# Modulated rows in natural column order, and stationary operands read with a stride of eight columns

### Which function is being tuned?

```python
u = modulate(rmsnorm(h, norm2), sh2, sc2)          # u: 256 x 1024
...
t = u.reshape(-1, d)
grp_logits = t @ w_grp + b_grp                     # 4 groups
exp_logits = (t @ w_exp + b_exp).reshape(n_tok, N_GROUPS, EXPERTS_PER_GROUP)
... # top group, top 2 experts in it, their gates
for gi in range(N_GROUPS):
    hid = silu(einsum('td,edf->tef', t, w1[gi])) * einsum('td,edf->tef', t, w3[gi])
    hid = hid * gate[:, gi, :, None]
    out = out + einsum('tef,efd->td', hid, w2[gi])
```

### Which lines change?

`modulate` writes `u_tm` in natural column order from contiguous inputs. The order that the weights ask for is now made by the view `u_every`, in which block k is every eighth column from k on. The router's transposes and the matmuls of `gather` take their stationary operand from this view, with a stride of eight columns (32 bytes). The counts of instructions and all other operands stay.

```diff
+        u_every = u_tm[:, :, :].rearrange("p q (j k) -> p q k j", k=KT)
...
-                tile_to_feature_major(u_tm, q)
+                for half in range(2):
+                    transposes([(128 * j, u_every[:, q, 4 * half + j, :]) for j in range(4)])
...
-                    f = slice(512 * half + 128 * j, 512 * half + 128 * j + 128)
                     for q in range(QT):
-                        last = pe.matmul(y_bank[half][:, 128 * j:128 * j + 128], u_tm[:, q, f], sel[:, q, :],
+                        last = pe.matmul(y_bank[half][:, 128 * j:128 * j + 128], u_every[:, q, 4 * half + j, :], sel[:, q, :],
                                          start=(q == 0), stop=(q == 1))
...
-                by_row, by_tile = "p (j k) -> p j k", "p (k j) -> p j k"
-                dve.tensor_tensor(u_tm[:, q, :].rearrange(by_tile, k=KT), o_tm[:, q, :].rearrange(by_row, k=KT),
-                                  mod[:, 3072:4096].rearrange(by_row, k=KT), ALU.add).then_inc(S["r_out"], 1)
+                dve.tensor_tensor(u_tm[:, q, :], o_tm[:, q, :], mod[:, 3072:4096], ALU.add).then_inc(S["r_out"], 1)
```

### Where does the old version spend its time?

How to read it: one execution, slowest core, us unless ns; L and a number is a source line. 1 busy time by engine, 2 the same in 40 slices (tenths; PEclk the granted TensorE clock), 3 DMA queues, 4 the chain that set the end, 5 groups by cost and what they waited for, 6 DMA issues and landing times. The chain is left out here.

```text
span 1256.7 us, 18968 instructions
## 1 busy us (share of the span) xinstructions
PE 1144.2 (91%) x7725; PEld 943.5 (75%) x7726; DVE 712.1 (57%) x1096; ACT 499.2 (40%) x844; POOL 106.5 (8%) x123
## 2 busy tenths in 40 slices
PE   7998999999899999999999999999999899595665
PEld 5887799999699879999978767887887566363333
DVE  3577787777866678777785234555456622111114
ACT  3567444443555544444354322345443122131111
POOL 5000001011000000001000000000000122222220
PEclk9999999999999999999989977999999799797878
DMA  9942387887463238778735512645448568989992
GB/s 274 281 168 84 120 270 275 291 293 273 164 209 135 83 121 300 280 289 297 244 109 128 167 34 68 205 126 176 168 167 334 234 238 356 418 326 415 417 417 117
DMA packets 124549, 285.04 MB, mean 227 GB/s; under 512 B 11549, under 2 KB 72218, under 8 KB 115904
## 3 DMA queue, kind: packets, MB, share of 16 engines
q1 hardware_dynamic: 114416, 248.77, 55.3%
q0 software_dynamic: 10064, 35.32, 8.6%
HBM read 281.87 MB, written 2.20 MB: 226 GB/s over the span
## 5 line engine op out<-in xcount | busy, mean ns | idle before, releaser
L1803 DVE TENSOR_TENSOR w_lo<-ring,w_hi 128x1024 fp32r<-128x1024 f32 (+1 forms) x272 | 319.5, 1211 | 95.8 <-ACT w_hi L1370 86.1
L1370 ACT ACTIVATE w_hi<-ring 128x1024 fp32r<-128x1024 f32 (+1 forms) x272 | 277.5, 1050 | 150.6 <-PE acc L634 133.2
L632 PE MATMUL pp<-x_hi,w_hi 128*128 128x256 f32 x896 | 259.8, 290 | 3.0 <-DVE x_lo L1788 2.0
L633 PE MATMUL pp<-x_lo,w_hi 128*128 128x256 f32 x896 | 255.8, 285 | 0.0
L634 PE MATMUL pp<-x_hi,w_lo 128*128 128x256 f32 x896 | 255.7, 285 | 0.0
L632 PEld LDWEIGHTS pp<-x_hi,w_hi 128*128 128x128 f32 x896 | 174.2, 194 | 12.0 <-issue 7.0
L633 PEld LDWEIGHTS pp<-x_lo,w_hi 128*128 128x128 f32 x896 | 174.3, 194 | 1.4 <-issue 0.2
L634 PEld LDWEIGHTS pp<-x_hi,w_lo 128*128 128x128 f32 x896 | 174.1, 194 | 0.0
L632 PE MATMUL acc<-w_hi,x_hi 128*128 128x512 f32 (+2 forms) x320 | 128.1, 400 | 5.3 <-DVE x_lo L1788 4.1
L634 PE MATMUL acc<-w_hi,x_lo 128*128 128x512 f32 (+2 forms) x320 | 123.4, 386 | 0.0
L633 PE MATMUL acc<-w_lo,x_hi 128*128 128x512 f32 (+2 forms) x320 | 123.3, 385 | 0.0
(11 more groups left out here) (360 smaller groups left out, 1786.6 us busy)
## 6 DMA issues: line engine op xcount, KB each, us to landing
ring<-in_w_up_dram SPq DMA_DIRECT2D x32, 1024.0 KB, 5.4
ring<-in_w_down_dram SPq DMA_DIRECT2D x32, 1024.0 KB, 6.6
exp_ring<-in_w_dram SPq DMA_DIRECT2D x32, 1024.0 KB, 16.1
stage<-in_w_ada_dram POOLq DMA_DIRECT2D x48, 512.0 KB, 6.2
ring<-in_w_in_dram SPq DMA_DIRECT2D x24, 1024.0 KB, 5.3
big<-in_w_dram SPq DMA_DIRECT2D x24, 1024.0 KB, 14.5
mod<-in_w_dram SPq DMA_DIRECT2D x16, 1024.0 KB, 14.5
ring<-in_w_in_a_dram SPq DMA_DIRECT2D x12, 1024.0 KB, 14.5
```

The lines of the kernel that those rows point to most:

```text
L632: pe.matmul(out, lhs[0], rhs[0], start=start, stop=False)
L633: pe.matmul(out, lhs[0], rhs[1], start=False, stop=False)
L1370: act.activation(shaped(high_half(b, k), raw), raw, ACT.Copy).then_inc(S["hi_ready"], 1)
L1803: dve.tensor_tensor(shaped(low_half(b, k), raw), raw, shaped(high_half(b, k), raw), ALU.subtract).then_inc(S["lo_ready"], 1)
```

### How long did it take before?

| what | before |
|---|---|
| median of 3 runs | 1260.2 us (1256.74 to 1261.05) |
| the profiled execution, its time and its span | 1258.51 us, 1256.7 us |
| TensorE matmul busy (PE) | 1144.2 us, 91% |
| TensorE weight load busy (PEld) | 943.5 us, 75% |
| VectorE busy (DVE) | 712.1 us, 57% |
| DMA, mean over the span | 227 GB/s |

### Did it help?

Change in run time: +1.7%.

The changed kernel takes 1280.62 us (median of 4 runs, 1279.45 to 1282.24), the kernel before 1259.41 us beside it. The ratio is 1.0171, with a 95% interval of 1.0149 to 1.0194: slower by 21.2 us. The profiled execution has a span of 1278.0 us, against 1256.7 us before.

What follows compares the result with a forecast made beforehand. Bound by a serial VectorE, TensorE and router chain up to the loop's first chunk, then by TensorE or weight transfers in turn. Terms 13.4 + 0.7 - 1.4 = +12.7 us gave 1273 us, range 1257 to 1288.

Steps and rivals of the forecast that it cites:

- The size of one load: Gather's stationary loads on TensorE: the stride adds 88 ns a load at VectorE's price per element, about 70 showing.
- the six sets of 32 records: Gathers ahead of the loop, first chunk, first two-chunk group's end, two chunks from 1092 to 1129 us, last chunk: 13.4 us.
- longer gathers cost nothing: Expert loop from 1129 to 1229 us: weight transfers set the pace, DMA share 1.01, TensorE busy 61 of 100 us.
- VectorE's forecast 1.4 us: Serial chain before the loop: two additions lose their strided reading, saving 2 x 0.7 us.
- The router's transposes were to cost 0.7 us: Router ahead of the loop: eight exposed transposes with strided loads, 0.09 us more each.

### Why was the prediction right, and where its sum was off?

**The direction and the cause held.** It was forecast, with a chance of 0.59 for slower, that TensorE would pay for reading its stationary operand with a stride, and that this would outweigh what VectorE saves. The main cause of the 21.2 us is the weight load of the gather, the matmul that collects the next chunk's tokens: it rose from 192 to 335 ns, and sixteen gather records in a row from 1.98 to 4.00 us. With only the gather put back to neighbouring columns, and the rows and the router's transposes left as changed, the kernel took 1257.3 us, where the changed one takes 1280.6 and the one before 1260 us. The range of 1257 to 1288 us around the forecast of 1273 us held the time, but it would have held the time before too. The forecast loss was 12.7 us, the measured one 21.2 us.

**What the stride does.** On contiguous columns a load overlaps the matmul before it, and records follow each other every 124 ns (1.98 us / 16). With the stride of eight they follow every 250 ns (4.00 us / 16), at a granted clock of 1.00 in those stretches of both traces. Only the load's operand changed, so the load now sets the pace. Its cost grows as fewer of the elements lie close together: in the first half of the gather 16 records took 2.08 us when they read every second column, 2.99 us for every third and 4.00 us for every eighth, and in the second half 3.73 us for every fourth, where neighbouring columns take 1.79 us. The Trainium skill, page "SBUF — State Buffer", section "Door 1: The DMA port swizzle", says of 16-byte lines that "each access that crosses to a new line pays a penalty". These four numbers agree with that. The same section of the Trainium skill also counts a stride of four fp32 elements as free; here it took 3.73 us against 1.79 us, and the measurement decides. That each new line costs something is an explanation that fits these strides; the 3.50 us at a stride of sixteen against 3.81 us at eight do not follow from it.

**The size of one load was too small.** The prediction took what the stride costs VectorE's addition, 0.69 ns an element, as TensorE's price too: 88 ns for a load of 128 columns, of which it let 70 ns show. The load got 143 ns longer, and 250 - 124 = 126 ns of that show. VectorE's price was not TensorE's, and the matmul over 128 columns beside the load hides little of the surplus. At 126 ns the six sets of 32 records that the prediction counted as open come to 24.2 us, not 13.4.

**The count of open gathers was nearly right; one was left out.** A chunk's gather has 32 records in its two halves. The prediction counted six such sets that nothing hides; there are seven. It left out the second chunk without a reason. There the product with w2 waits for a transfer that the chain shows with 12.40 us, but TensorE is idle for little of that: it is busy for 11.63 us of 13 us, as this window of the kernel before shows (us, busy time of PE, PEld, DVE, ACT and POOL, granted clock, DMA share, GB/s):

```profile
1028.00:1041.00 13.00, 11.63 (x144) 8.46 (x140) 1.90 (x6) 2.62 (x7) 0.00 (x0) 1.00 1.01 396
```

TensorE's work and the transfer ran side by side. In the changed kernel the transfer is no longer on the chain, and TensorE goes from one chunk into the next without a pause.

**What waits gave back was left out.** Seven sets of 4.04 us are 28.3 us (2.02 us for each half). VectorE's saving is 1.24 us, measured as the shorter way to the loop with the gather contiguous. That leaves 27.0 us, of which 21.3 us show at the last products with w2; the other 5.7 us were given back. About 0.6 us went ahead of the loop, 1.6 us in the second chunk, and in the two places where TensorE next waits for weights the delay falls back from 12.6 to 10.7 us (at the gather that moved from 1102.43 to 1113.17 us) and from 18.8 to 17.2 us (at the last chunk's, from 1229.54 to 1246.78 us). The prediction's sum had neither these 5.7 us nor the seventh set of 4.0 us. That the two nearly cancel was luck.

Not all of the 5.7 us is time that TensorE waited less. In the two last places the matmuls with w1 and w3 that follow the pause took 9.92 and 9.13 us before and 9.10 and 8.62 us after, 1.3 us less together, at granted clocks of 0.71 and 0.77 against 0.78 and 0.82 (means between the two levels, 0.50 for 1.2 GHz and 1.00 for 2.4 GHz). This does not follow the stride: both the kernel before and the one with the gather alone put back read neighbouring columns, and in the latter the two took 8.54 and 8.44 us at 0.83 and 0.84. What sets it stays open.

What TensorE waited for in the loop of the kernel before (engine, line, what; us in total, times, longest):

```profile
PE pp L1247 <- POOL exp_ring L573: 51.2, 4, 13.8
PE tp L1283 <- DMA o_tm<-in_w_dram: 3.0, 3, 1.2
```

and in that of the changed kernel:

```profile
PE pp L1248 <- POOL exp_ring L574: 34.6, 4, 9.9
```

The 51.2 us became 34.6 us, most of it in the stretch where the transfers set the pace and where longer gathers cost nothing, as forecast. The waits for w2 (`o_tm<-in_w_dram`) are gone.

**Why so little was given back where groups have two chunks.** The weights of the next group can only be loaded once TensorE has used those of this one, so the transfers idle until it releases the place. The third chunk, the second of its group, shows it: first the products with w1 and w3, then the rest up to the release. In the kernel before:

```profile
1044.40:1051.30 6.90, 6.90 (x132) 4.09 (x121) 1.93 (x5) 1.97 (x2) 0.69 (x1) 1.00 0.66 275
1051.30:1061.00 9.70, 9.70 (x87) 6.71 (x86) 2.92 (x3) 3.01 (x7) 6.71 (x4) 1.00 0.91 351
```

with only the second half of each gather strided:

```profile
1051.20:1058.00 6.80, 6.80 (x129) 3.90 (x121) 1.93 (x5) 1.97 (x2) 2.60 (x2) 1.00 0.49 202
1058.00:1069.70 11.70, 11.70 (x84) 8.75 (x84) 1.46 (x3) 3.02 (x7) 4.81 (x3) 1.00 0.91 359
```

and in the changed kernel:

```profile
1053.00:1059.90 6.90, 6.90 (x132) 3.95 (x121) 1.94 (x5) 1.97 (x2) 3.27 (x2) 1.00 0.18 76
1059.90:1073.60 13.70, 13.70 (x84) 10.73 (x84) 1.47 (x3) 3.02 (x7) 4.14 (x3) 1.00 0.77 306
```

The columns are those of the window above. With the DMA share taken away from 1, the transfers idle for 0.34 x 6.9 + 0.09 x 9.7 = 3.2 us before, for 0.51 x 6.8 + 0.09 x 11.7 = 4.5 us with one half strided, and for 0.82 x 6.9 + 0.23 x 13.7 = 8.8 us with both. Striding one half added 1.3 us of this idle time, striding the other as well 4.3 us. This fits the times: the one half cost 10.2 us in all (1257.3 to 1267.45 us) and the other 13.2 us more (1267.45 to 1280.6 us), although each adds the same 2.02 us to a gather. The transfers are not the whole reason. The chains, set equal at the first addition into u_rows, show where the one half lost 5.1 of its 14.1 us against the kernel with the gather alone put back: 0.6 us ahead of the loop, 1.7 us in the second chunk, 1.9 us at the pause after the fourth chunk and 0.9 us at the pause before the last. The other half lost nothing in any of these places. In the first two there was no wait left. In the last two TensorE still pauses, but the transfers end as much later as TensorE does; that their idle time sets this is argued from these windows, and no run tried it alone.

**The two small terms.** Of VectorE's forecast 1.4 us, 1.24 us came. The router's transposes were to cost 0.7 us; the eight that lie open took 1.98 us before and 1.99 us after, so nothing. They ran at a granted clock of 0.50 (1.2 GHz) in both kernels, about 248 ns each, so these rows do not show what they would cost on the chain at the full clock.

### What carries over to other kernels?

A layout that one producer makes once should be paid there: here the stride in two additions cost 1.24 us on the way to the loop, and in the 352 weight loads of the gather 23.3 us (1280.6 - 1257.3). Price a strided stationary operand by whether its load still fits behind the matmul beside it; with 128 float32 columns of each it did not from a stride of three on, while a stride of two was nearly free. And a transfer on the chain of waits is slack only as far as the engine that waits for it is idle meanwhile.

### What did the runs show of the hardware that was not expected?

The price levels off and then falls a little: sixteen gather records took 3.73 us at stride 4, 3.81 us at 8 and 3.50 us at 16. Why 16 is cheaper than 8 stays open.

The router's transposes read the same strided view without getting slower on the path, where the granted clock was 0.50. Their loads rose less: in the first tile, at a granted clock of 1.00, the weight loads of eight transposes took, in the kernel before (start us, us, engine, line, operation, count),

```profile
978.76 0.86 PEld L594 LDWEIGHTS tp<-consts,u_rows 128*128 128x128 f32 x8 [1.95 <-DVE u_rows L2322]
```

and in the changed kernel

```profile
978.01 0.97 PEld L595 LDWEIGHTS tp<-consts,u_rows 128*128 128x128 f32 x8 [1.27 <-DVE u_rows L2322]
```

that is, 107 and 121 ns for each in the row. A transpose leaves one record in the trace and a plain float32 matmul two, with different paces; why the stride costs the transposes so much less was not tried.
